# A two-layer hybrid trunk on one core: column projections in 512-wide halves, and another placement of tiles in SBUF

**Trace summary.** The page is one execution under the profiler, slowest core; times in us unless marked ns, Lnnn a source line. Parts: engine busy times, 40 slices in busy tenths (PEclk is TensorE's granted clock), DMA queues, the critical chain, the costliest instruction groups (busy, mean ns, idle before and its releaser), DMA issues.

```text
span 1879.9 us, 27619 instructions
## 1 busy us (share of the span) xinstructions
PE 1851.3 (98%) x10803; PEld 1619.8 (86%) x10803; DVE 1401.3 (75%) x1385; ACT 1070.5 (57%) x925; POOL 16.3 (1%) x33
## 2 busy tenths in 40 slices
PE   8999999999999999999999999999999999999996
PEld 8999998999999999888888888888888888888885
DVE  7677566545457775666889888888898888888986
ACT  4543443443345434435767667677676766776764
POOL 2000000000000000000000000000000000000000
PEclk9999999999999999999999999999999999999999
DMA  7555446455545544456999999999999999999993
GB/s 225 165 157 157 127 143 207 136 191 189 180 150 165 157 142 128 169 176 225 368 337 351 365 334 356 363 324 365 337 352 366 332 355 369 320 366 347 340 371 139
DMA packets 261676, 486.24 MB, mean 259 GB/s; under 512 B 10720, under 2 KB 105056, under 8 KB 261600
## 3 DMA queue, kind: packets, MB, share of 16 engines
q1 hardware_dynamic: 260848, 482.53, 74.2%
q0 software_dynamic: 752, 2.63, 0.4%
HBM read 484.08 MB, written 1.05 MB: 258 GB/s over the span
## 4 chain that ended last, share of the span: by engine, by line
PE 96%; DVE 2%; ACT 1%; issue 0%; DMA 0%; DVEq 0%; ACTq 0%
PE ps L836 29%; PE ps L837 29%; PE ps L838 28%; PE ps L842 6%; PE ps L1133 1%; PE ps L1026 1%; DVE w_lo L1226 0%; PE ps L1005 0%; PE ps L977 0%; PE ps L858 0%; PE ps L889 0%; PE ps L891 0%; ACT w_hi L626 0%; DMA mem<-in_mem_dram 0%; DVE xT_lo L1282 0%
## 5 line engine op out<-in xcount | busy, mean ns | idle before, releaser
L626 ACT ACTIVATE w_hi<-raw 128x2048 fp32r<-128x2048 f32 x316 | 587.4, 1895 | 81.1 <-PE ps L838 68.1
L1231 DVE TENSOR_TENSOR w_lo<-raw,w_hi 128x2048 fp32r<-128x2048 f32 x192 | 433.8, 2287 | 51.2 <-ACT w_hi L626 50.7
L1226 DVE TENSOR_TENSOR w_lo<-raw,w_hi 128x2048 fp32r<-128x2048 f32 x121 | 277.2, 2292 | 179.0 <-ACT w_hi L626 178.3
L837 PE MATMUL ps<-w_lo,xe_hi 128*128 128x512 f32 x640 | 252.4, 394 | 0.0
L1231 DVE TENSOR_TENSOR w_lo_new<-raw_new,w_hi_new 128x2048 fp32r<-128x2048 f32 x96 | 216.8, 2286 | 23.5 <-ACT w_hi_new L626 23.5
L836 PE MATMUL ps<-xT_hi,w_hi 128*128 128x256 f32 x736 | 211.9, 288 | 0.0
L838 PE MATMUL ps<-xT_hi,w_lo 128*128 128x256 f32 x736 | 208.1, 283 | 0.0
L837 PE MATMUL ps<-xT_lo,w_hi 128*128 128x256 f32 x736 | 208.1, 283 | 0.0
L626 ACT ACTIVATE silu_g<-ps 128x512 f32<-128x512 f32 x67 | 40.1, 598 | 282.8 <-PE ps L838 282.8
L836 PE MATMUL ps<-w_hi,xT_hi 128*128 128x256 f32 (+1 forms) x672 | 200.5, 298 | 0.0
L837 PE MATMUL ps<-w_lo,xT_hi 128*128 128x256 f32 (+1 forms) x672 | 196.9, 293 | 0.0
(11 more groups left out here) (292 smaller groups left out, 3329.5 us busy)
## 6 DMA issues: line engine op xcount, KB each, us to landing
raw<-in_moe_w_up_dram SPq DMA_DIRECT2D x96, 1024.0 KB, 5.1
raw<-in_moe_w_down_dram SPq DMA_DIRECT2D x80, 1024.0 KB, 4.9
raw<-in_moe_w_gate_dram SPq DMA_DIRECT2D x64, 1024.0 KB, 5.1
raw<-in_w_in_dram SPq DMA_DIRECT2D x62, 1024.0 KB, 5.2
raw_new<-in_moe_w_gate_dram SPq DMA_DIRECT2D x48, 1024.0 KB, 5.1
raw_new<-in_moe_w_down_dram SPq DMA_DIRECT2D x32, 1024.0 KB, 4.9
raw_new<-in_moe_w_up_dram SPq DMA_DIRECT2D x16, 1024.0 KB, 5.2
raw<-in_ffn_w_gate_dram SPq DMA_DIRECT2D x11, 1024.0 KB, 5.2
```

What stands on the lines that cost most here:

```text
L626: return eng.activation(dst, src, func, **kw)
L837: eng.matmul(dst, a[0], b[1], start=False, stop=False)
L1226: tt(lo[c % RAW][:, 0:kt * n_], raw[c % RAW][:, 0:kt * n_], hi[c % HI][:, 0:kt * n_].bitcast(f32), ALU.subtract).then_inc(lo_done, 1)
L1231: tt(lo_moe[m % MRAW][:, :], raw_moe[m % MRAW][:, :], hi_moe[m % MHI][:, :].bitcast(f32), ALU.subtract)\
```

**Old kernel.**

| what | value |
|---|---|
| median of 3 runs | 1891.33 us (1889.83 to 1891.4) |
| the profiled execution, its own time | 1881.81 us |
| its span in the trace | 1879.9 us |
| mean granted TensorE clock | 0.996 of full speed |
| PE busy | 1851.3 us (98%), 10803 matmuls |
| DVE busy | 1401.3 us (75%) |
| ACT busy | 1070.5 us (57%) |
| DMA | 486.24 MB, mean 259 GB/s; in the expert stage 320 to 371 GB/s by slices of 47 us |
| share of PE in the chain that ended last | 96% |

**Task.**

```python
for layer in range(2):                                    # D_MODEL 1024, SEQ 256, f32
    u = _rmsnorm(x, norm_mix[layer])
    proj = u @ w_in[layer]                                # 8200 columns
    q_m, k_m, v_m, o_m, if_m, q_d, k_d, v_d, q_x, gate_pre = jnp.split(proj, split_points, axis=-1)
    h_m = ...      # xLSTM of 4 heads from q_m, k_m, v_m, if_m, times sigmoid(o_m)
    h_d = ...      # dilated attention from q_d, k_d, v_d
    h_x = _memory_attention(q_x, _rmsnorm(mem, norm_mem[layer]), w_mem_kv[layer])
    g_m, g_d, g_x = jnp.split(jax.nn.sigmoid(gate_pre), 3, axis=-1)
    merged = g_m * (h_m @ w_br_m[layer]) + g_d * (h_d @ w_br_d[layer]) + g_x * (h_x @ w_br_x[layer])
    x = x + merged @ w_out[layer]
    u = _rmsnorm(x, norm_ffn[layer])
    # layer 0: dense SwiGLU, 2816 wide; layer 1: top 2 of 8 experts, each a SwiGLU 3584 wide
    x = x + (_swiglu(u, ...) if layer == 0 else _moe_swiglu(u, ...))
return _rmsnorm(x, norm_final)
```

**Modification.** The projections of form T (`v_mem`, `v_m`, `o_m`, the first 512 columns of `v_d`, and the gates) are done 512 columns at a time. A chunk then holds 512 rows by 512 columns; two chunks (`q` 0 and 1) make one wide unit, which holds both PSUM banks, one for each token tile. The order of some units and extras is shifted to fit. In SBUF, `x` goes from behind `xT` to `r1`, and `qk_mT` and `hmT` take its place. The experts' stationary tiles (`xe`, and `expertT` in place of `hiddenT`) go onto `xT`, the dense layer's `hiddenT` onto `x_normed`, two of the three additional `w_hi` tiles of the expert stage onto `qk_mT` and `x_normed`, and the rows for the gather (`x_normed_hi`, `x_normed_lo`) up to `f0`. At the start of the expert stage one chunk's split comes later, since its tile lies on `x_normed`.

```diff
+    def wide(c0, kind, i):
+
+        return [(c0, "W", (kind, i), q) for q in range(2)]
+
+    def unit_chunk(w, c0, form, q):
+        if form == "W":
+            return chunk(w, 4 * q, 4, c0, HC)
+        return chunk(w, 0, KT, c0, 2 * MH if form == "N" else UC)
...
-        units = [(i * UC, "F", ("km", i)) for i in range(XW // UC)] + [(XW + i * UC, "T", ("vm", i)) for i in range(XW // UC)]
-        for i, (c0, form, to) in enumerate(units):
-            step("unit", c=chunk(mem, 0, KT, c0, UC), form=form, to=to, l=l, ex=[], src="mem")
+        units = [(i * UC, "F", ("km", i), None) for i in range(XW // UC)] + wide(XW, "vm", 0)
+        for i, (c0, form, to, q) in enumerate(units):
+            step("unit", c=unit_chunk(mem, c0, form, q), form=form, q=q, to=to, l=l, ex=[], src="mem")
...
-        add("qx", C_QX, XW, "F")
-        units.append((C_IF, 2 * MH, "T", ("if", 0)))
-        add("qm", C_QM, MW, "F")
-        add("km2", C_KM, MW, "F")
-        add("vml", C_VM, MW, "T")
-        add("qd", C_QD, DW, "F")
-
-        q0, q1, k0, k1, v0, v1, d0, *rest = units[3:]
-        units[3:] = [q0, v0, q1, v1, k0, d0, k1, *rest]
-        add("kd", C_QD + DW, DW, "F")
-        add("om", C_OM, MW, "T")
-        add("vd", C_VD, DW, "T")
-        add("g", C_G, 3 * D, "T")
+                units.append((c0 + i * UC, "F", (kind, i), None))
+
+        add("qx", C_QX, XW)
+        units.append((C_IF, "N", ("if", 0), None))
+        add("qm", C_QM, MW)
+        units.extend(wide(C_VM, "vml", 0))
+        add("km2", C_KM, MW)
+        add("qd", C_QD, DW)
+
+        k0, k1, d0 = units[7:10]
+        units[7:10] = [k0, d0, k1]
+        add("kd", C_QD + DW, DW)
+        units.extend(wide(C_OM, "om", 0))
+        units.extend(wide(C_VD, "vd", 0))
+        units.append((C_VD + HC, "T", ("vd", 2), None))
+        for i in range(3 * D // HC):
+            units.extend(wide(C_G + i * HC, "g", i))
...
         o_xthi = top[0]
         xthi = at("xT_hi", [P, KT, S], f32r)
         xtlo = at("xT_lo", [P, KT, S], f32r)
-        o_x = top[0]
-        x = at("x", [P, TT, D])
+
+        o_qk = top[0]
+        qk = at("qk_mT", [P, 2 * MH, S])
+        hmT = [at("hmT_hi", [P, 4, S], f32r, off=o_qk), at("hmT_lo", [P, 4, S], f32r, off=o_qk + 4 * S * 4)]
+        o_xn = top[0]
         xn = at("x_normed", [P, TT, D])
+        o_gain = top[0]
         gain = at("gain", [P, D])
-        o_xn, o_gain = o_x + TT * D * 4, o_x + 2 * TT * D * 4
...
         r1 = top[0]
-        qk = at("qk_mT", [P, 2 * MH, S])
-        hmT = [at("hmT_hi", [P, 4, S], f32r, off=r1), at("hmT_lo", [P, 4, S], f32r, off=r1 + 4 * S * 4)]
+        x = at("x", [P, TT, D])
...
-        hin = [at(f"w_hi_new{i}", [P, CH], f32r, off=o) for i, o in enumerate((g0 + 2 * CH * 4, r1 + 36864, r1 + 45056))]
+        hin = [at(f"w_hi_new{i}", [P, CH], f32r, off=o) for i, o in enumerate((g0 + 2 * CH * 4, o_qk, o_xn))]
...
-        hThi = at("hiddenT_hi", [P, 2, 4 * P], f32r, off=f0 + 8192)
-        hTlo = at("hiddenT_lo", [P, 2, 4 * P], f32r, off=f0 + 12288)
-        xehi = at("xe_hi", [P, KT, P], f32r, off=r1)
-        xelo = at("xe_lo", [P, KT, P], f32r, off=r1 + 4096)
+        hThi = at("hiddenT_hi", [P, 2, 4 * P], f32r, off=o_xn)
+        hTlo = at("hiddenT_lo", [P, 2, 4 * P], f32r, off=o_xn + 4096)
+
+        xehi = at("xe_hi", [P, KT, P], f32r, off=o_xthi)
+        xelo = at("xe_lo", [P, KT, P], f32r, off=o_xthi + 4096)
+        eThi = at("expertT_hi", [P, 2, 4 * P], f32r, off=o_xthi + 8192)
+        eTlo = at("expertT_lo", [P, 2, 4 * P], f32r, off=o_xthi + 12288)
         yhi = at("y_hi", [P, D], f32r, off=r1 + 8192)
         ylo = at("y_lo", [P, D], f32r, off=r1 + 12288)
         pick = at("pick", [P, TT, P], f32r, off=r1 + 16384)
         put = at("put", [P, TT, P], f32r, off=r1 + 17408)
-        gain_f = at("gain_final", [P, D], off=o_xthi + KT * S * 4)
-
-        xnhi = [at(f"x_normed_hi{t}", [P, D], f32r, off=(o_vaug, o_gain)[t]) for t in range(TT)]
-        xnlo = at("x_normed_lo", [P, TT, D], f32r, off=o_xn)
+        gain_f = at("gain_final", [P, D], off=f0 + 24576)
+
+        xnhi = [at(f"x_normed_hi{t}", [P, D], f32r, off=f0 + 16384 + t * D * 4) for t in range(TT)]
+        xnlo = at("x_normed_lo", [P, TT, D], f32r, off=f0 + 8192)
...
+                product[a["u"]] = (unit_done, n_unit_done)
+                product[a["u"] + 1] = (chunk_used, a["c"] + 1)
...
+            def wide_unit(kind, i, u):
+                for t in range(TT):
+                    src = ps[:, (u + t) % 2, :]
+                    eng.wait_ge(*product[u + t])
+                    if kind == "vm":
+                        act(vm[:, t, :], src).then_inc(unit_act, 1)
+                    elif kind == "vd":
+                        act(vd[:, t, 0:HC], src).then_inc(unit_act, 1)
+                    elif kind == "vml":
+                        act(vaug[:, t, :, 0:MD], src.rearrange("p (h d) -> p h d", h=MH)).then_inc(unit_act, 1)
+                    else:
+                        dst = so[:, t, :] if kind == "om" else gates[:, i // 2, t, (i % 2) * HC:(i % 2 + 1) * HC]
+                        act(dst, src, ACT.Tanh, scale=0.5).then_inc(unit_act, 1)
...
-                        split_hi(NDC - 1 + AHEAD)
                         for t in range(TT):
                             eng.wait_ge(normed, 2 * TT)
                             act(xnhi[t][:, :], xn[:, t, :]).then_inc(xn_hi, 1)
+                        eng.wait_ge(xn_lo, TT)
+                        split_hi(NDC - 1 + AHEAD)
...
-                wait_bank(eng, u)
+                if a["q"] != 1:
+                    wait_bank(eng, u)
...
+                elif a["form"] == "W":
+                    q = a["q"]
+                    for t in range(TT):
+                        if q == 0 and t:
+                            wait_bank(eng, u + t)
+                        for k in range(4):
+                            last = mm3(ps[:, (u + t) % 2, :], parts(xT, slice(None), 4 * q + k, slice(t * P, (t + 1) * P)),
+                                       parts(w, slice(None), k), q == 0 and k == 0, q == 1 and k == 3)
+                        if q and t == 0:
+                            last.then_inc(unit_done, 1)
...
-                        hT = parts((hThi, hTlo), slice(None), j % 2, slice(kk * P, (kk + 1) * P))
+                        hT = parts((eThi, eTlo), slice(None), j % 2, slice(kk * P, (kk + 1) * P))
...
-                if "c" in a and a.get("pos") != 0:
+                if "c" in a and a.get("pos") != 0 and a["c"] != NDC - 1:
...
-                for m in range(0 if r else AHEAD, MAHEAD):
+                for m in range(0 if r else AHEAD - 1, MAHEAD):
```

More of the change, by code:

```diff
@@ L103, in mixer_plan, with add @@
         units = []
-        def add(kind, c0, width, form):
+        def add(kind, c0, width):
             for i in range(width // UC):
-                units.append((c0 + i * UC, UC, form, (kind, i)))
-        add("qx", C_QX, XW, "F")
-        units.append((C_IF, 2 * MH, "T", ("if", 0)))
-        add("qm", C_QM, MW, "F")
-        add("km2", C_KM, MW, "F")
-        add("vml", C_VM, MW, "T")
-        add("qd", C_QD, DW, "F")
-        q0, q1, k0, k1, v0, v1, d0, *rest = units[3:]
-        units[3:] = [q0, v0, q1, v1, k0, d0, k1, *rest]
-        add("kd", C_QD + DW, DW, "F")
-        add("om", C_OM, MW, "T")
-        add("vd", C_VD, DW, "T")
-        add("g", C_G, 3 * D, "T")
+                units.append((c0 + i * UC, "F", (kind, i), None))
[13 more added lines that the diff above has]
+            units.extend(wide(C_G + i * HC, "g", i))
         extras = {
-            2: [("memA", 0)], 3: [("memC", 0), ("cacc", 0)], 4: [("memE", 0), ("memA", 1), ("conv", 0)],
-            5: [("memC", 1), ("cacc", 1)], 6: [("memE", 1), ("memA", 2), ("conv", 1)],
+            2: [("memA", 0)], 3: [("memC", 0), ("cacc", 0)], 4: [("memE", 0), ("memA", 1), ("cacc", 1), ("conv", 0)],
+            5: [("memC", 1), ("conv", 1)], 6: [("memE", 1), ("memA", 2)],
             7: [("memC", 2), ("cacc", 2)], 8: [("memE", 2), ("memA", 3), ("conv", 2)],
@@ L136, in mixer_plan @@
         }
-        for s, (c0, n, form, to) in enumerate(units):
-            plan.append(("unit", dict(c=chunk(w, 0, KT, c0, n), form=form, to=to, l=l, ex=extras.pop(s, []), src="x")))
+        for s, (c0, form, to, q) in enumerate(units):
+            plan.append(("unit", dict(c=unit_chunk(w, c0, form, q), form=form, q=q, to=to, l=l, ex=extras.pop(s, []),
+                                      src="x")))
         assert not extras
@@ L171, in hybrid_trunk @@
     mixer_plan(1)
-    plan.append(("unit", dict(c=chunk(moe_router[0], 0, KT, 0, E), form="T", to=("route", 0), l=1, ex=[], src="x")))
+    plan.append(("unit", dict(c=chunk(moe_router[0], 0, KT, 0, E), form="N", q=None, to=("route", 0), l=1, ex=[], src="x")))
     NDC = len(chunks)
@@ L287, in hybrid_trunk @@
         resid = at("residue", [P, 2, P])
-        diff = at("diff", [P, P], i32, off=r1)
-        diffm = at("diff_masked", [P, 2, P], i32, off=r1 + 512)
```

(44 more changed lines are left out.)

**Outcome.** Faster: a run takes 1.6% less time than it did.

The changed kernel takes 1857.1 us (median of 4 runs, 1855.9 to 1858.37) against 1890.58 us before (1884.98 to 1891.4); the ratio is 0.9837, 95% interval 0.9817 to 0.9857. The profiled execution took 1857.94 us, with a span of 1856.0 us. The profile of before was taken in a run of 1881.81 us, faster than all four of these, so the two spans differ by only 23.9 us where the medians differ by 33.5 us.

What follows compares the result with a forecast made beforehand. The prediction took TensorE, busy 98% of the span, to bound the kernel by its pace between matmuls. It summed 1891.3 - 12.5 (wide halves) - 23 (placement) + 2 (losses) to about 1858 us, range 1848 to 1873.

Steps and rivals of the forecast that it cites:

- wide halves: Projections of 20 units per layer: 1920 matmuls of 0.120 us become 960 of 0.227 us, saving 12.5 us.
- both main terms: Projections done 512 columns wide, saving 12.5 us, and tiles placed low in SBUF, saving 23 us together.
- the losses: Later split at the expert stage's start and changed order of extras may open waits, an estimated 1 to 3 us.
- Placement, expert stage: Expert stage, 4032 matmuls: five tiles of seven save 6.5 ns a matmul (18.7 us), two save 2.2 ns (2.5 us).
- The mechanism as the prediction put it: Experts' matmuls: each whose two operands lie far apart in SBUF takes some 6.5 ns more.
- Placement elsewhere: Dense layer's 264 down matmuls and the hmT branch: the new placement saves an estimated 2 us.
- The strongest way to slower: Bank pairs and moved extras stall TensorE 1 to 2 us per wide unit, weight traffic limits experts: near 1905 us; slower 0.05.

**Why the prediction was right.**

The prediction was 1858 us, within 1848 to 1873, and the measured median is 1857.1 us. The main cause of the gain is the placement of the experts' tiles, with the wide halves second: with the placement alone the kernel took 1867.3 us and with the wide halves alone 1873.4 us, against 1888.7 us for the kernel before on the same chip. That the median came within 1 us of the forecast is partly luck: both main terms came out 1 to 2 us smaller and the losses larger, while a shorter end of 2.3 us came unforeseen, and the median of before moves with TensorE's clock (1890.6 us in one set of four runs, 1888.7 us in a later one of eight). In what follows the low part of SBUF is the first 132 KB of each partition as the layout fills it, the high part is from 136 KB on, and a step is the time from the start of one matmul to the next. Term by term:

**Placement, expert stage.** Forecast 21.2 us, from 0.2333 us a step where the weights lie low and the stationary tile high, and 0.227 us where both lie low. Measured, from the first gather to the last matmul, 1013.99 us became 994.83 us: 19.2 us. The steps are 0.2265 us in the changed kernel, also for the two additional `w_hi` tiles, and 0.2335 us if only the projections are changed. What is missing is mostly behind the transposes of `hidden`: behind each of the 56 sets, ten steps take some 36 ns more than ten of 0.2266 us, an estimated 2.0 us in all, which the forecast had left out.

**The mechanism as the prediction put it: missed in part.** It was "some 6.5 ns for each matmul whose two operands lie far apart". The size holds for long runs of such matmuls. Distance isn't what counts: in the kernel before, the additional `w_hi` tile at 124 to 132 KB was slow with `xe` right behind it at 136 KB, and with `xe` at 72 KB it was fast. The timeline of PE in the kernel before, then with the placement alone, for that tile:

```profile
1339.18 0.40 PE L836 MATMUL ps<-w_hi_new,xe_hi 128*128 128x512 f32 x1
...
1341.75 0.40 PE L838 MATMUL ps<-w_hi_new,xe_lo 128*128 128x512 f32 x1
...
1335.08 0.39 PE L842 MATMUL ps<-w_hi_new,xe_hi 128*128 128x512 f32 x1
...
1337.58 0.39 PE L844 MATMUL ps<-w_hi_new,xe_lo 128*128 128x512 f32 x1
```

These are 11 steps in 2.57 us, 0.2336 us, and 11 in 2.50 us, 0.227 us. Nor is the price one of the single matmul. With only the stationary tiles moved low, a chunk whose `w_hi` lies high took 0.232 us for every step, also for the third of them that reads only low tiles, and the chunk after it, all low, went on so for 2 us before it came to 0.2267 us. That kernel gained 11.5 us in the experts where pricing each matmul alone gave 16 us. It made no difference to the whole change, which leaves no such chunks in the expert stage.

**Placement elsewhere.** Forecast 2 us, for the dense layer's down products and the branch products. From the last transposes ahead of the dense layer to the first of the next mixer, the placement alone went from 212.6 to 211.3 us, 1.4 us. From the first branch products to the next normed transposes it went from 58.5 to 58.2 us in each layer. Together that is the forecast 2 us.

**Wide halves.** Forecast 12.5 us, from 48 steps of 0.120 us against 24 of 0.227 us. At full clock, the stretch from the first memory scores to the branch products of layer 0 took 209.91 us before and 204.95 us with the wide halves alone, 5.0 us for the nine wide units of the input projection, where the forecast prices give 5.6 us. Twice that, and the memory values, make an estimated 11 us, a little under the forecast; the small rest was not traced.

**The losses.** Forecast 1 to 3 us, measured 4.6 us at the start of the expert stage, in the step from the last normed transposes to the first gather (20.8 us before, 25.4 us in the changed kernel). ScalarE waits there for `x_normed_lo` and splits a chunk before it evacuates the router's products, so the routing starts 15.9 instead of 14.8 us behind the transposes: 1.1 us. The other 3.5 us are the clock, which the forecast had not priced: from the start of the routing to the gather it is 6.0 us at a granted clock of 1.00 before and 9.4 us at 0.51 in the changed kernel. This doesn't need the new order. With the wide halves alone and with the stationary tiles alone, both with the order of before, the clock there was 0.59 and 0.66, and the whole step took 23.0 and 23.2 us. With the evacuation put first, the changed kernel's step took 20.8 us and the kernel 1851.2 us, 5.9 us less, of which the clock's mean explains about half.

**What it left out: the clock in the mixers.** In the changed kernel's profile the granted clock also falls in the narrow unit of both mixers, the one with the input and forget gates, 8 and 16 columns wide. The timeline of PE there:

```profile
55.98 0.26 PE L938 MATMUL ps<-w_hi,xT_hi 128*128 128x16 f32 x1
56.09 0.30 PE L936 MATMUL ps<-w_hi,xT_lo 128*128 128x8 f32 x1
56.25 0.36 PE L938 MATMUL ps<-w_hi,xT_hi 128*128 128x16 f32 x1
56.47 0.35 PE L936 MATMUL ps<-w_hi,xT_lo 128*128 128x8 f32 x1
```

A step goes from 0.11 to 0.21 us in the middle of the unit, with no idle time of TensorE ahead of it. The granted clock comes to 0.50, which is 1.2 of the 2.4 GHz. It stays there for some 7 us and costs 3.2 us in each layer. The Trainium skill, "TensorE: Matmul & The Clock Gate", Part 1, says that the clock has these two states and that the point where it changes varies from run to run; the trace agrees with both: it fell at 56.2 us here and at 59.7 us with the placement alone. In the profile of before, the same unit has the full clock. Its other runs do not look so: of eight later ones, four have a mean clock of 0.993 to 0.995 and took 1881.9 to 1888.2 us, and four have 0.988 to 0.992 and took 1889.2 to 1891.7 us. With the placement alone, which leaves the projections untouched, the narrow units themselves kept the full clock and it fell 0.6 to 0.8 us behind them, for half as long (0.93 over the same 25 us). So the fall doesn't need the wide halves, and the runs of before lose to the clock as well, though no trace shows where. That is why the whole gain is 33.5 us by the medians and 23.9 us by the two profiles. With a filling matmul behind all but the last of the narrow unit's k steps the clock stayed at 1.00 in both layers, which ties the fall to this unit; the filling cost as much as it gave back (1856.2 us).

Since a lower clock stretches nearly every part of a span that TensorE fills, span times mean clock puts the runs on one footing. The clock is given to 0.001, so each product is good to about 1 us; the eight runs of before still give 1867.1 to 1873.1 us. The table has the means over the runs of each kernel:

| kernel | span x clock | against before |
|---|---|---|
| before | 1870.7 us | |
| placement alone | 1850.9 us | -19.8 |
| wide halves alone | 1857.8 us | -12.9 |
| the change | 1839.5 us | -31.2 |

The two parts add up to 32.7 us, against 31.2 us for the whole, and the prediction had priced them at 23 and 12.5 us less 2.

**A small gain that nobody forecast.** From the last matmul to the end it is 13.0 us before and 10.7 us after; 10.7 us also with the wide halves alone, and 12.9 us with the placement alone. The chain that ended last shows it. Before:

```profile
1868.55 0.61 ACT junk L626
1869.35 2.85 issue
1874.57 0.75 DVE x_normed L1291
```

After:

```profile
1846.99 0.61 ACT junk L649
1847.79 0.56 issue
1850.72 0.75 DVE x_normed L1338
```

VectorE takes up the final scale 2.3 us sooner after ScalarE's last sum of squares. It has 14 instructions fewer in the kernels with wide halves (1371 against 1385); why this step is shorter in them was not tried.

The strongest way to slower, stalls of 1 to 2 us in each wide unit by its two banks, did not come: PE's waits have no row for it, and all of them add up to 18.6 us where it was 16.0 us before, the 2.5 us at the routing being the difference. Nor did the weight traffic limit the experts; it reached 376 GB/s in a slice, where 371 was the most before.

**What to carry to other kernels.**

Where TensorE is busy throughout, read its pace from the starts of successive matmuls of one width, and compare it between stages: 6.7 ns in 227 ns, unseen in every busy share, were worth 19 us here. In this kernel the pace was best with weights and stationary tile together in the first 132 KB of the layout; in another one, compare the steps of two placements before relying on it. Before two profiles are subtracted, compare their mean clock with that of the other runs: here the profile of before was 9 us under the median, at a mean clock of 0.996 where runs near the median had 0.992 or 0.993. The same holds inside a profile: 3.5 of the 4.6 us that one stretch grew by were a lower clock, while the waits show only that TensorE sat idle.

**What the runs showed of the hardware.**

- A 512-wide f32r matmul steps by 0.2265 to 0.2267 us if its tiles are low and by 0.2333 us if the moving tile is low and the stationary one high; with the moving tile high and the stationary one low it is 0.232 us; with the additional `w_hi` tile and `xe` high and `w_lo` low it is 0.229 us. The line lies between 132 and 136 KB from the start of the layout: the `w_hi` tile at 124 to 132 KB was slow with `xe` at 136 KB (0.2336 us) and fast with `xe` at 72 KB (0.227 us). Why, and whether the addresses or something that goes with them decides, stays open.
- The slow pace outlasts a chunk with tiles on both sides by about 2 us. Steps of 0.231 us for about 2 us also stand behind the f32 transposes of `hidden`, but there the place isn't shown to be the cause. They follow in the same way on four f32 matmuls that read only `qk_mT`, which lies low in the changed kernel (9 steps in 2.08 us):

```profile
142.02 0.82 PE L878 MATMUL ps<-qk_mT 128*128 128x256 f32 x4
...
142.90 0.39 PE L873 MATMUL ps<-w_lo,xT_hi 128*128 128x512 f32 x1
...
144.98 0.39 PE L873 MATMUL ps<-w_lo,xT_hi 128*128 128x512 f32 x1
```

- From 256 to 512 columns the step grows from 0.1200 to 0.2267 us, by 106.7 ns: at 2.4 GHz that is one column a cycle, and 13.3 ns on top at both widths. The Trainium skill, "TensorE: Matmul & The Clock Gate", section "Wait — 56ns, not 53.3ns?", has a fixed 2.5 ns on top at full clock. The measured 13.3 ns differ from that, and decide for f32r operands of this kernel, where each matmul has its own weight load.
- The granted clock fell while TensorE was without a gap, in the middle of a unit of 8 and 16 wide matmuls every 0.11 us, in some runs and not in others. With a 128-wide f32 matmul between them it stayed at 1.00 in both layers of the one profile taken.
